# Expert ring loads in the order of freed places, and one-hots moved to a body's first tiles

## The chip, the cores and the metric

One core of one Trainium2 chip runs the whole program. The metric is the device time of one execution in microseconds; a comparison uses the median of several.

## What is computed

Two trunk layers run over 384 tokens (128 context, 256 latent). Each layer ends in a PEER block, a retrieval among 128 x 128 single-neuron experts, and the change lies in that block alone:

```python
def block(xb):
    q = (xb @ wq).reshape(P, PEER_HEADS, 2, D_HALF)
    s = jnp.einsum('phcd,ckd->phck', q, sk)
    sv, si = lax.top_k(s, PEER_TOPK)
    ...
    fv, fi = lax.top_k(cand, PEER_TOPK)
    eidx = jnp.take_along_axis(cidx, fi, axis=-1)
    gate = jax.nn.softmax(fv, axis=-1)
    ue, ve = eu[eidx], ev[eidx]
    act = gelu(jnp.einsum('phkd,pd->phk', ue, xb))
    return jnp.einsum('phk,phkd->pd', gate * act, ve)
```

## The kernel before

For the 256 latent tokens the kernel computes all experts densely. 16 query tiles, 128 u tiles and 128 v tiles of 128 x 1024 floats (512 KB) pass in a fixed sequence of 272 positions through a ring of four places (`ring`, position modulo 4). For the 128 context tokens it gathers rows: GpSimd fetches 256 rows a layer into five buffers (`rows`, L714) and VectorE works them off (`take_row`, L2034 for the first half, L2041 for the second).

**Stages.** After 64 positions at the start (two parts: queries, and the first 48 u tiles) come the `PHASES` of L139 to L145, each a loop over bodies of four tiles, numbered 0 to 3 here. Stage 0 has four bodies of u tiles. Stages 1 and 2 have 16 bodies each with tiles v, u, v, u. Stages 3 and 4 have eight bodies each with four v tiles. The fifth entry of a phase says how many **gates** stand at each tile.

**Kinds.** A tile of kind D is split in two: ScalarE rounds it (`round_tile`, L776) and VectorE subtracts (`rest`, L2015). TensorE then multiplies the two parts (L1425 for a u tile, 24 matmuls; L1495 for a v tile, 12). The ring place of a D tile is free as soon as its rest is done. Kind N (tile 2 of each body in stages 1 to 4) is multiplied whole out of the ring (L1504, 8 matmuls), and its place is free only after that. ScalarE rounds tile e+4 after TensorE has used tile e, since both share a place of the buffer `split`; VectorE does `rest(e+4)` in its piece for tile e.

**Gates.** For a group of eight tokens VectorE builds one-hots (`hots`, L1986, L1990, L1996), TensorE multiplies them (`tokens`, L1487, 16 short matmuls into one of two banks), and VectorE multiplies the bank into the activations (`gate`, L2008). In VectorE's piece for tile k stand, in this order: for each gate of the tile `hots(g + 1)` and `gate(g - 1)`, then `rest`, then `coef_lo` (L2025, the small part of the next body's v coefficients; ScalarE's `coef_hi`, L973, comes first), then the context rows. TensorE does a tile's `tokens` ahead of the tile's product. `tokens` number g needs `hots(g)` and `gate(g - 2)`. So the one-hots that TensorE uses at a gate are built in VectorE's piece of the gate before it. A part's last `gate` stands in the last body's tile 3, behind `rest` and `coef_lo`.

**Loads.** SyncE issues each tile's load in the order of use (`experts`), and each `load` first waits until the ring place is free (`tile_free`). The queue is in order: a load that waits holds the later ones.

Of the kernel before, what the change touches and what calls it, by code (L numbers as in the profile page):

```python
# [42 lines left out]
RING = 4  # L43
# [3 lines left out]
JQ = NK // QT  # L47
TL = T_LAT
GRP = TL // JQ
SEQ_TILES = 16 + NK * 2  # L50
# [66 lines left out]
def dense(n):  # L117

    return n + 1 - (SEQ_TILES if n >= POS["pw1"] else 0)
# [4 lines left out]
START = [("q", j) for j in range(16)] + [("u", j) for j in range(U_START)]  # L124
# [4 lines left out]
class Phase:  # L129
# [8 lines left out]

PHASES = (  # L139
    Phase(64, 4, "uuuu", "NNNN", (2, 2, 2, 2), 1, 16, None, 0, (1, 2, 1, 2)),  # L140
    Phase(80, 16, "vuvu", "DDND", (0, 1, 0, 1), 2, 0, 0, 1, (1, 1, 2, 1)),
    Phase(144, 16, "vuvu", "DDND", (0, 1, 0, 1), 3, 0, 1, 2, (1, 1, 2, 1)),
    Phase(208, 8, "vvvv", "DDND", (1, 1, 1, 1), None, 0, 2, 3, (1, 1, 1, 1)),
    Phase(240, 8, "vvvv", "DDND", (0, 0, 0, 0), None, 0, 3, None, (1, 1, 2, 1)),
)  # L145
KIND = "P" * N_START + "".join(p.kind * p.bodies for p in PHASES)
# [8 lines left out]
def upto(kinds, e):  # L155

    return sum(KIND[:e + 1].count(k) for k in kinds)


def split_v(p):  # L160

    return [k for k in range(4) if p.what[k] == "v" and p.kind[k] != "N"]
# [106 lines left out]
def build_trunk(nc, x_t, small_d, mixer_d, w_tiles, e_u, e_v, u_rows, v_rows, y_t, s_new):  # L269
    ctx = ExitStack()  # L270
    with ctx:
# [60 lines left out]
        def sm(name, a=0, b=None):  # L332
            buf, at = (small, SM) if name in SM else (smallm, MX)
            o, n = at[name]
            return buf[:, o + a:o + (n if b is None else b)]
# [241 lines left out]
        def head_tile(i):  # L577

            if i < 4:
                return smallm[:, i * D:(i + 1) * D]  # L580
            if i < 7:
                return h_sb[:, (i - 4) * D:(i - 3) * D]
            if i == 7:
                return ar(3072 + 2 * T, D)
            return ar(ZP + A_CH * (TS + 2) + (i - 8) * D, D)
# [26 lines left out]
        @block.sync  # L612
        def _(sp):
            def put(n, src, free, count):

                if free is not None:
                    sp.wait_ge(free, count)
                sl = n % RING
                sp.dma_start(ring[:, sl * D:(sl + 1) * D], src).then_inc(w_land[sl], 16)

            def tile_free(l, e):

                if KIND[e] == "P":
                    return lo_pool, RESTS["P"] * l + upto("P", e)
                if KIND[e] == "D":
                    return lo_dve, RESTS["D"] * l + upto("D", e)
                return tile_used, SEQ_TILES * l + e + 1 + SPLIT

            def load(n, src):
                m = n - RING  # L630
                if m < 0:
                    put(n, src, None, 0)
                elif m < N_DENSE0:
                    put(n, src, dense_used, dense(m))
                elif m < POS["pw1"]:
                    put(n, src, *tile_free(0, m - N_DENSE0))
                elif m < POS["peer1"]:
                    put(n, src, dense_used, dense(m))
                else:
                    put(n, src, *tile_free(1, m - POS["peer1"]))  # L640

            def experts(l, wq):

                base = POS["peer%d" % l]
                for k, (kind, j) in enumerate(START):
                    load(base + k, w_tiles[wq + j] if kind == "q" else e_u[l, j])
                for stage in PHASES:
                    u, v = stage.u0, 0
                    for e in range(stage.first, stage.first + 4 * stage.bodies):
                        if stage.what[e % 4] == "u":  # L650
                            load(base + e, e_u[l, stage.uq * JQ + u])
                            u += 1
                        else:
                            load(base + e, e_v[l, stage.vq * JQ + v])
                            v += 1

            sp.dma_start(small[:, :], small_d).then_inc(s_small, 16)
            xd = x_t.rearrange("(c p) t -> p c t", p=P)
            for c in (0, 4):
                sp.dma_start(x3[:, c:c + 4], xd[:, c:c + 4]).then_inc(s_x, 16)  # L660
            for i in range(HEAD_T):
                sp.dma_start(head_tile(i), w_tiles[i]).then_inc(head_land[i // 2], 16)
            half = NMIXER // 2
            for n in range(N_DENSE0):
                load(n, w_tiles[HEAD_T + n])

                if n == POS["in"] + 4:
                    sp.dma_start(smallm[:, 0:half], mixer_d[:, 0:half]).then_inc(s_mixer, 16)
                if n == POS["in"] + 6:
                    sp.dma_start(smallm[:, half:], mixer_d[:, half:]).then_inc(s_mixer, 16)  # L670

            sp.wait_ge(rw_evV, RW_EV[RW_AT[(1, "S", 1)]][1])
            for d in range(2):
                sp.dma_start(s_new[d].rearrange("q p i -> p q i"), sm("s0", d * 256, (d + 1) * 256)
                             .rearrange("p (q i) -> p q i", i=HEAD)).then_inc(s_out, 16)
            experts(0, T_Q0)
            for n in range(POS["pw1"], POS["peer1"]):
                load(n, w_tiles[n - POS["pw1"] + T_PW1])
            experts(1, T_Q1)
            for c in range(0, DC, 2):  # L680
                sp.wait_ge(y_ready, c + 2)
                sp.dma_start(y_t.rearrange("(c p) t -> p c t", p=P)[:, c:c + 2], ph[:, c:c + 2]).then_inc(s_out, 16)
            sp.wait_ge(s_out, 16 * (2 + DC // 2))
# [946 lines left out]
        def _(dve):  # L1630
# [287 lines left out]
            def peer_dve(l):  # L1918
# [82 lines left out]
                def gate(g):  # L2001

                    q, t = g // JQ, slice(g % JQ * GRP, (g % JQ + 1) * GRP)
                    if g % JQ == 0:
                        dve.wait_ge(gelu_done, U0 + (q + 1) * JQ + 2)
                    dve.wait_ge(tok_mm, M0 + g + 3)
                    dst = buf4[:, q % 2, :, t]
                    dve.scalar_tensor_tensor(dst, bank[(7, 4)[g % 2]][:, 0:JQ * GRP].rearrange("p (t j) -> p j t", j=JQ),  # L2008
                                             1.0 / GATE_UP, dst, ALU.mult, ALU.mult).then_inc(mult_done, 1)
# [34 lines left out]
                def row_coefs(n, a, b):  # L2044

                    dve.wait_ge(dots_act, 2 * l + n + 1)
                    dve.scalar_tensor_tensor(row_gate[:, a:b], dots[:, a:b], 1.0 / GATE_UP, routes[:, 2, 0, a:b],
                                             ALU.mult, ALU.mult).then_inc(coef_done, 1)
                    dve.wait_ge(coef_done, 2 * l + n + 1)

                dve.wait_ge(ctx_h, 2 * l + 2)
                g = row = 0
                hots(0)
                for at, stage in enumerate(PHASES):
                    for k in split_v(stage):
                        coef_lo(at, 0, k)
                    if stage.vq == 1:
                        row_coefs(0, 0, FIRST_DOTS)
                    if stage.vq == 2:
                        row_coefs(1, FIRST_DOTS, SLOTS)  # L2060
                    for i in range(stage.bodies):
                        for k in range(4):
                            e = stage.first + 4 * i + k
                            for _ in range(stage.gates[k]):
                                if g + 1 < NK:
                                    hots(g + 1)
                                if g % JQ != 0:
                                    gate(g - 1)
                                g += 1
                            if e + SPLIT < SEQ_TILES and KIND[e + SPLIT] == "D":  # L2070
                                rest(e + SPLIT)
                            if k in split_v(stage) and i + 1 < stage.bodies:
                                coef_lo(at, i + 1, k)
                            if i == stage.bodies - 1 and k == 3 and stage.gq is not None:
                                gate(g - 1)
                            for _ in range(stage.rows[k]):
                                take_row(row)
                                row += 1
                dve.wait_ge(row_used, R0 + N_ROWS)
                dve.tensor_tensor(row_sum[:, 0], row_sum[:, 0], row_sum[:, 1], ALU.add).then_inc(ctx_sum, 1)  # L2080
                for c in range(DC):
                    dve.wait_ge(out_t, 8 * l + c + 1)
                    residual(l, 40, c, bank[6 + c % 2], out_used)

            peer_dve(0)
            dve.wait_ge(out_used, 16)
            norm_dve(1, 0)
# [158 lines left out]
```

## Time and profile before

| what | value |
|---|---|
| median of 3 runs | 2995.14 us (2994.09 to 2998.56) |
| the profiled execution | 2993.03 us, span 2991.2 us |
| TensorE matmul busy | 2586.3 us, 86% of the span |
| VectorE busy | 2202.6 us, 74% |
| ScalarE busy | 873.0 us, 29% |
| GpSimd busy | 1098.6 us, 37% |
| mean granted TensorE clock | 0.934 of full speed |
| chain that ended last, shares | PE 58%, DVE 20%, DMA 12%, issue 4%, ACT 4% |

A busy share is an average over the whole program; stages differ, so the rows below are taken from single stages. PE is TensorE, DVE is VectorE, ACT is ScalarE, POOL is GpSimd and SPq is SyncE's queue of DMA issues.

### The profile page before, as it was taken

Reading aid. Unit: us, or ns where it says so; the run is one execution under the profiler, and the core shown is the slowest. Engines: PE = TensorE matmul, PEld = TensorE weight load, DVE = VectorE, ACT = ScalarE, POOL = GpSimd, SP = SyncE. Lnnn points to the kernel's source line nnn. Section 1 sums busy time; section 2 is a strip of 40 time slices with the busy share of each in tenths; the row PEclk is TensorE's granted clock in tenths of the full one; section 3 lists DMA queues with packets and bytes.
Section 4 is the critical chain, followed back from the end, with each engine's and each line's share of the span. In section 5 each row is a group of like instructions: output and inputs, shape, how many; then the busy total and the mean of one; then the engine's idle time right before and its main releaser. Section 6 shows DMA issues by size and latency. Waiting matters only on the chain.

```text
span 2991.2 us, 55108 instructions
## 1 busy us (share of the span) xinstructions
PE 2586.3 (86%) x21740; PEld 2028.4 (68%) x21740; DVE 2202.6 (74%) x4401; ACT 873.0 (29%) x1447; POOL 1098.6 (37%) x699
## 2 busy tenths in 40 slices
PE   6978888999969988887779898899869989996787
PEld 5937686699856766665457554899747767774465
DVE  2625264489968987887778793699959988897877
ACT  3322221344202222222223322545012222222233
POOL 4400000469614443443225000579424444442233
PEclk8958889999989999998989899999979999998998
DMA  6341311335657887886559224345748888885577
GB/s 252 121 162 65 132 42 58 124 127 181 223 174 275 324 318 292 322 320 247 211 187 397 90 92 141 109 153 177 255 154 324 329 300 318 320 323 210 187 277 273
DMA packets 177596, 641.96 MB, mean 215 GB/s; under 512 B 20512, under 2 KB 22560, under 8 KB 177184
## 3 DMA queue, kind: packets, MB, share of 16 engines
q1 hardware_dynamic: 103712, 371.41, 34.9%
q0 software_dynamic: 73728, 268.47, 25.0%
q8 instruction: 99, 1.62, 0.2%
q14 instruction: 57, 0.47, 0.0%
HBM read 637.96 MB, written 1.84 MB: 214 GB/s over the span
## 4 chain that ended last, share of the span: by engine, by line
PE 58%; DVE 20%; DMA 12%; issue 4%; ACT 4%; POOL 1%; SPq 1%; ACTq 0%; DVEq 0%; POOLq 0%
PE banks L1425 19%; PE banks L1495 10%; DMA ring<-in_e_u 8%; PE banks L1504 6%; PE banks L1108 5%; PE banks L1366 4%; DVE rows L2034 4%; PE banks L1180 3%; DVE split L2015 3%; DVE picks L2041 3%; ACT split L776 3%; DVE hot_i L1986 3%; DVE hot_g L1996 2%; PE banks L1487 2%; DMA ring<-in_w_tiles 2%
## 5 line engine op out<-in xcount | busy, mean ns | idle before, releaser
L1425 PE MATMUL banks<-h_parts,split 128*128 128x256 f32 (+1 forms) x6144 | 831.0, 294 | 11.1 <-POOL h_parts L721 9.7
L1425 PEld LDWEIGHTS banks<-h_parts,split 128*128 128x128 f32 x6144 | 793.5, 193 | 15.4 <-issue 9.1
L776 ACT ACTIVATE split<-ring 128x1024 fp32r<-128x1024 f32 x416 | 437.8, 1053 | 723.2 <-DMA ring<-in_e_u 517.8
L704 POOL TENSOR_TENSOR split<-ring,split 128x1024 fp32r<-128x1024 f32 x128 | 342.4, 2693 | 702.4 <-ACT split L776 701.8
L2015 DVE TENSOR_TENSOR split<-ring,split 128x1024 fp32r<-128x1024 f32 x288 | 351.4, 1220 | 285.5 <-ACT split L776 285.2
L714 POOL DMA_INDIRECT rows<-in_e_v,row_at x256 | 339.0, 1324 | 551.6 <-DVE picks L2041 507.5
L1495 PE MATMUL banks<-split,coef_parts 128*128 128x512 f32 x1920 | 509.3, 420 | 27.8 <-DVE coef_parts L2025 27.8
L714 POOL DMA_INDIRECT rows<-in_u_rows,row_at x256 | 331.9, 1296 | 515.0 <-DVE dots L2034 483.0
L1495 PEld LDWEIGHTS banks<-split,coef_parts 128*128 128x128 f32 x1920 | 379.7, 203 | 117.3 <-DVE coef_parts L2025 31.9
L1487 PEld LDWEIGHTS banks<-hot_g,hot_i 128*128 128x128 f16 x4096 | 123.4, 97 | 338.9 <-DVE hot_g L1996 297.2
L1504 PE MATMUL banks<-ring,coef_whole 128*128 128x512 f32 x768 | 349.7, 598 | 0.0
L1487 PE MATMUL banks<-hot_g,hot_i 128*128 128x32 f16 x4096 | 144.3, 178 | 229.1 <-DVE gated L2008 226.7
L2041 DVE SCALAR_TENSOR_TENSOR picks<-rows,row_gate,picks 128x1024 f32<-128x1024 f32 x252 | 315.7, 1277 | 5.1 <-DMA rows<-in_e_v,row_at 5.1
L2034 DVE CUSTOM_DVE_ANT_0 rows<-rows,h_ctx 128x1024 f32<-128x1024 f32 x256 | 304.4, 1217 | 0.0
L1504 PEld LDWEIGHTS banks<-ring,coef_whole 128*128 128x128 f32 x768 | 141.0, 191 | 141.3 <-issue 140.0
L1986 DVE TENSOR_TENSOR hot_i<-iota_h,routes_t 128x1024 f16<-128x1024 f16 x256 | 175.4, 685 | 7.1 <-PE banks L1487 7.0
L1108 PE MATMUL banks<-h_sb,ring 128*128 128x384 f32 x416 | 141.5, 500 | 2.2 <-ACT h_sb L816 2.2
L973 ACT ACTIVATE coef_parts<-gated 128x256 fp32r (+1 forms) x160 | 65.0, 411 | 264.8 <-PE banks L1495 253.4
L1996 DVE TENSOR_TENSOR hot_g<-hot_j,gate_t 128x256 f16<-128x256 f16 x512 | 126.3, 288 | 8.7
L1433 PE MATMUL banks<-h_plain,ring 128*128 128x256 f32 x512 | 128.2, 407 | 0.0
L1108 PEld LDWEIGHTS banks<-h_sb,ring 128*128 128x128 f32 x416 | 81.4, 196 | 59.6 <-issue 5.3
L1433 PEld LDWEIGHTS banks<-h_plain,ring 128*128 128x128 f32 x512 | 101.7, 204 | 14.4
(281 smaller groups left out, 2765.4 us busy)
## 6 DMA issues: line engine op xcount, KB each, us to landing
ring<-in_e_u SPq DMA_DIRECT2D x256, 512.0 KB, 7.0
ring<-in_e_v SPq DMA_DIRECT2D x256, 512.0 KB, 7.3
ring<-in_w_tiles SPq DMA_DIRECT2D x167, 512.0 KB, 4.5
arena<-in_w_tiles SPq DMA_DIRECT2D x9, 512.0 KB, 16.5
rows<-in_u_rows,row_at POOLq DMA_INDIRECT x256, 6.9
rows<-in_e_v,row_at POOLq DMA_INDIRECT x256, 7.1
smallm<-in_w_tiles SPq DMA_DIRECT2D x4, 512.0 KB, 9.0
x_sb<-in_x_t SPq DMA_DIRECT2D x2, 768.0 KB, 6.7
```

Of the source, the lines that this page charges most:

```text
L704: pool.tensor_tensor(split[:, (2 * p_ + 1) * D:(2 * p_ + 2) * D], ring[:, r * D:(r + 1) * D], split[:, 2 * p_ * D:(2 * p_ + 1) * D].bitcas ...
L714: pool.indirect_dma_start(row_slot(n), None, table, bass.IndirectOffsetOnAxis(ap=row_at[:, s:s + 1], axis=0))\
L776: act.activation(split[:, 2 * p_ * D:(2 * p_ + 1) * D], ring[:, r * D:(r + 1) * D], ACT.Copy)\
L1108: mm = pe.matmul(out, wt(n, c), rhs[c], start=(c == 0), stop=(c == DC - 1))
L1425: mm = pe.matmul(out, part(e, x, c * P, (c + 1) * P), hp4[:, y, c, t0:], start=(c == 0 and x == 0 and y == 0), stop=(c == DC - 1 and x == 1))
L1487: mm = pe.matmul(bank[(7, 4)[s % 2]][:, x * JQ:(x + 1) * JQ], oh_i[:, s % 2, x, :], oh_g[:, s % 2, x, y, :], start=(y == 0), stop=(y == 1))
L1495: mm = pe.matmul(bank[2 * b + hf][:, :], cp4[:, sl, x, b * P:(b + 1) * P], part(e, y, hf * 512, (hf + 1) * 512), start=False, stop=True, s ...
L1504: mm = pe.matmul(bank[2 * b + hf][:, :], coef_whole[:, sl * TL + b * P:sl * TL + (b + 1) * P], ring[:, r + hf * 512:r + (hf + 1) * 512], s ...
L1986: dve.tensor_tensor(pairs(oh_i[:, s]), pairs(iota_h[:, :].unsqueeze(1).to_broadcast([P, GRP, P])), routeT[:, 0, t].unsqueeze(2).to_broadca ...
L2015: dve.tensor_tensor(split[:, (2 * p_ + 1) * D:(2 * p_ + 2) * D], ring[:, r * D:(r + 1) * D], split[:, 2 * p_ * D:(2 * p_ + 1) * D].bitcast ...
L2034: dve.tensor_tensor_reduce(row_, row_, h_ctx[:, :], 1.0, 0.0, ALU.mult, ALU.add, dots[:, s:s + 1]).then_inc(row_used, 1)
L2041: dve.scalar_tensor_tensor(row_sum[:, s % 2], row_, row_gate[:, s:s + 1], row_sum[:, s % 2], ALU.mult, ALU.add).then_inc(row_used, 1)
```

## The change

Three edits. `LOAD_ORDER` sorts the loads of a PEER block by an estimate of when the ring place comes free: one position after an N tile, two and a half positions before the place of a D tile. The gates of stages 1 and 2 go from tiles 1 and 3 to tiles 0 and 1; those of stage 3 from one at each tile to two at tile 0 and one at tiles 1 and 2. A part's last `gate` goes one tile ahead, to the piece after the last gated tile (or stays in tile 3, ahead of `rest`).

```diff
-    Phase(80, 16, "vuvu", "DDND", (0, 1, 0, 1), 2, 0, 0, 1, (1, 1, 2, 1)),
-    Phase(144, 16, "vuvu", "DDND", (0, 1, 0, 1), 3, 0, 1, 2, (1, 1, 2, 1)),
-    Phase(208, 8, "vvvv", "DDND", (1, 1, 1, 1), None, 0, 2, 3, (1, 1, 1, 1)),
+    Phase(80, 16, "vuvu", "DDND", (1, 1, 0, 0), 2, 0, 0, 1, (1, 1, 2, 1)),
+    Phase(144, 16, "vuvu", "DDND", (1, 1, 0, 0), 3, 0, 1, 2, (1, 1, 2, 1)),
+    Phase(208, 8, "vvvv", "DDND", (2, 1, 1, 0), None, 0, 2, 3, (1, 1, 1, 1)),
...
+def place_free(e):
+    return e + 1 if e >= 0 and KIND[e] == "N" else e - 2.5
+
+LOAD_ORDER = sorted(range(SEQ_TILES), key=lambda e: place_free(e - RING))
...
-                            load(base + e, e_u[l, stage.uq * JQ + u])
+                            tiles.append(e_u[l, stage.uq * JQ + u])
...
-                            load(base + e, e_v[l, stage.vq * JQ + v])
+                            tiles.append(e_v[l, stage.vq * JQ + v])
                             v += 1
+                for e in LOAD_ORDER:
+                    load(base + e, tiles[e])
...
+                    closing = min(3, sum(any(stage.gates[k:]) for k in range(4))) if stage.n_g else None
...
+                            if i == stage.bodies - 1 and k == closing:
+                                gate(g - 1)
                             if e + SPLIT < SEQ_TILES and KIND[e + SPLIT] == "D":
                                 rest(e + SPLIT)
                             if k in split_v(stage) and i + 1 < stage.bodies:
                                 coef_lo(at, i + 1, k)
-                            if i == stage.bodies - 1 and k == 3 and stage.gq is not None:
-                                gate(g - 1)
```

In stages 1 to 4 the load order of a steady body becomes tile 0, tile 1, then tile 2 of the body before, then tile 3.

How VectorE's queue moves in stage 1, from tile 3 of one body into tile 0 of the next (`split` is a rest, `hot_i` to `hot_g` the one-hots, `gated` a gate, `ISA rows` a context row). Before:

```order
L1986 TENSOR_TENSOR hot_i<-iota_h,routes_t 128x1024
L1990 TENSOR_TENSOR hot_j<-iota_h,routes_t 128x256
L1996 TENSOR_TENSOR hot_g<-hot_j,gate_t 128x8x32 x2
L2008 SCALAR_TENSOR_TENSOR gated<-banks,gated 128x32x8
L2015 TENSOR_TENSOR split<-ring,split 128x1024
L2034 ISA rows,dots<-rows,h_ctx 128x1024
L2034 ISA dots 128x1
L2015 TENSOR_TENSOR split<-ring,split 128x1024
L2025 TENSOR_TENSOR coef_parts<-gated,coef_parts 128x256
```

Now, at the same place:

```order
L2025 TENSOR_TENSOR split<-ring,split 128x1024
L2044 ISA rows,dots<-rows,h_ctx 128x1024
L2044 ISA dots 128x1
L1996 TENSOR_TENSOR hot_i<-iota_h,routes_t 128x1024
L2000 TENSOR_TENSOR hot_j<-iota_h,routes_t 128x256
L2006 TENSOR_TENSOR hot_g<-hot_j,gate_t 128x8x32 x2
L2018 SCALAR_TENSOR_TENSOR gated<-banks,gated 128x32x8
L2025 TENSOR_TENSOR split<-ring,split 128x1024
L2035 TENSOR_TENSOR coef_parts<-gated,coef_parts 128x256
```

The one-hots that TensorE uses at tile 1 stood ahead of tile 3's rest and now stand behind it and its row.

TensorE's queue in one body of stage 1 (`hot_g` rows are `tokens`, `coef_parts` the v product of tile 0, `h_parts` a u product, `coef_whole` the N tile). Before:

```order
L1495 MATMUL banks<-split,coef_parts 128x512 x12
L1483 ISA
L1484 ISA
L1487 MATMUL banks<-hot_g,hot_i 128x32 x16
L1517 REGISTER_ALU
L1418 REGISTER_ALU
L1425 MATMUL banks<-h_parts,split 128x256 x24
L1531 ISA
L1504 MATMUL banks<-ring,coef_whole 128x512 x4
```

Now:

```order
L1497 MATMUL banks<-hot_g,hot_i 128x32 x16
L1428 ISA
L1538 REGISTER_ALU
L1505 MATMUL banks<-split,coef_parts 128x512 x12
L1493 REGISTER_ALU
L1494 REGISTER_ALU
L1497 MATMUL banks<-hot_g,hot_i 128x32 x16
L1527 REGISTER_ALU
L1428 REGISTER_ALU
L1435 MATMUL banks<-h_parts,split 128x256 x24
L1541 ISA
L1514 MATMUL banks<-ring,coef_whole 128x512 x4
```

Two sets of `tokens` now stand one tile apart, with none ahead of tile 3.

VectorE in stage 3, from tile 3 of one body into tile 0 of the next; `picks` is a context row. Before:

```order
L2015 TENSOR_TENSOR split<-ring,split 128x1024
L2025 TENSOR_TENSOR coef_parts<-gated,coef_parts 128x256
L2041 SCALAR_TENSOR_TENSOR picks<-rows,row_gate,picks 128x1024
L1986 TENSOR_TENSOR hot_i<-iota_h,routes_t 128x1024
L1990 TENSOR_TENSOR hot_j<-iota_h,routes_t 128x256
L1996 TENSOR_TENSOR hot_g<-hot_j,gate_t 128x8x32 x2
L2008 SCALAR_TENSOR_TENSOR gated<-banks,gated 128x32x8
L2015 TENSOR_TENSOR split<-ring,split 128x1024
```

Now:

```order
L2025 TENSOR_TENSOR split<-ring,split 128x1024
L2035 TENSOR_TENSOR coef_parts<-gated,coef_parts 128x256
L2051 SCALAR_TENSOR_TENSOR picks<-rows,row_gate,picks 128x1024
L1996 TENSOR_TENSOR hot_i<-iota_h,routes_t 128x1024
L2000 TENSOR_TENSOR hot_j<-iota_h,routes_t 128x256
L2006 TENSOR_TENSOR hot_g<-hot_j,gate_t 128x8x32 x2
L2018 SCALAR_TENSOR_TENSOR gated<-banks,gated 128x32x8
L1996 TENSOR_TENSOR hot_i<-iota_h,routes_t 128x1024
L2000 TENSOR_TENSOR hot_j<-iota_h,routes_t 128x256
L2006 TENSOR_TENSOR hot_g<-hot_j,gate_t 128x8x32 x2
L2018 SCALAR_TENSOR_TENSOR gated<-banks,gated 128x32x8
L2025 TENSOR_TENSOR split<-ring,split 128x1024
```

The first one-hots behind the rest were for tile 1's `tokens` and are now for the second `tokens` of tile 0 itself.

## Rows read from the trace of the kernel before

**Rows 1.** Timeline, TensorE, whole-tile products opening or closing stages: start us, us, instruction.

```profile
908.09 3.60 PE L1504 MATMUL banks<-ring,coef_whole 128*128 128x512 f32 x8
...
1126.33 3.60 PE L1504 MATMUL banks<-ring,coef_whole 128*128 128x512 f32 x8
...
1395.99 5.38 PE L1504 MATMUL banks<-ring,coef_whole 128*128 128x512 f32 x8
...
1542.01 3.68 PE L1504 MATMUL banks<-ring,coef_whole 128*128 128x512 f32 x8
1563.25 3.59 PE L1504 MATMUL banks<-ring,coef_whole 128*128 128x512 f32 x8
```

**Rows 2.** Waits, stage 1, engines and SyncE's queue: us in total, times, longest us.

```profile
ACT split L776 <- DMA ring<-in_e_u: 114.5, 25, 8.0
...
PE banks L1487 <- DVE gated L2008: 18.2, 14, 2.1
...
SPq L619 <- PE banks L1504: 186.8, 15, 20.3
```

**Rows 3.** The page's DMA issues: count, KB each, median us from issue to landing.

```profile
ring<-in_e_u SPq DMA_DIRECT2D x256, 512.0 KB, 7.0
```

**Rows 4.** Timeline, all engines, one stage 1 body (in brackets: idle before, releaser).

```profile
905.02 3.23 PE L1425 MATMUL banks<-h_parts,split 128*128 128x256 f32 x24
...
908.42 1.06 ACT L776 ACTIVATE split<-ring 128x1024 fp32r<-128x1024 f32 x1 [2.19 <-PE banks L1425]
...
911.52 0.55 PE L1487 MATMUL banks<-hot_g,hot_i 128*128 128x32 f16 x16
...
911.92 3.12 PE L1425 MATMUL banks<-h_parts,split 128*128 128x256 f32 x24
...
918.04 3.11 PE L1425 MATMUL banks<-h_parts,split 128*128 128x256 f32 x24
918.38 1.06 ACT L776 ACTIVATE split<-ring 128x1024 fp32r<-128x1024 f32 x1 [6.13 <-DMA ring<-in_e_u]
...
919.47 1.23 DVE L2015 TENSOR_TENSOR split<-ring,split 128x1024 fp32r<-128x1024 f32 x1 [2.68 <-ACT split L776]
...
920.62 1.22 DVE L2034 CUSTOM_DVE_ANT_0 rows<-rows,h_ctx 128x1024 f32<-128x1024 f32 x1
...
920.99 3.60 PE L1504 MATMUL banks<-ring,coef_whole 128*128 128x512 f32 x8
...
921.76 1.22 DVE L2015 TENSOR_TENSOR split<-ring,split 128x1024 fp32r<-128x1024 f32 x1
...
924.38 0.68 DVE L1986 TENSOR_TENSOR hot_i<-iota_h,routes_t 128x1024 f16<-128x1024 f16 x1
...
926.40 0.56 PE L1487 MATMUL banks<-hot_g,hot_i 128*128 128x32 f16 x16 [1.81 <-DVE gated L2008]
```

**Rows 5.** Timeline, TensorE, stage 3, from tile 3 to tile 1.

```profile
1527.91 3.00 PE L1495 MATMUL banks<-split,coef_parts 128*128 128x512 f32 x12
...
1537.12 0.60 PE L1487 MATMUL banks<-hot_g,hot_i 128*128 128x32 f16 x16 [2.94 <-DVE gated L2008]
...
1537.56 4.19 PE L1495 MATMUL banks<-split,coef_parts 128*128 128x512 f32 x12
```

**Rows 6.** Timeline, TensorE: tokens after a wait, and a lowered u product.

```profile
1028.63 4.42 PE L1425 MATMUL banks<-h_parts,split 128*128 128x256 f32 x24
...
1212.88 0.56 PE L1487 MATMUL banks<-hot_g,hot_i 128*128 128x32 f16 x16 [2.22 <-DVE gated L2008]
...
2388.78 0.56 PE L1487 MATMUL banks<-hot_g,hot_i 128*128 128x32 f16 x16 [1.75 <-DVE gated L2008]
```

**Rows 7.** Windows: stretch, length, each engine's busy us, PEclk (granted clock), DMA share, GB/s.

```profile
1027.50:1033.50 6.00, 5.32 (x43) 5.24 (x44) 5.97 (x12) 0.00 (x0) 2.77 (x3) 0.72 0.97 367
1536.90:1541.70 4.80, 4.58 (x32) 3.63 (x33) 4.14 (x8) 0.00 (x0) 1.14 (x1) 0.66 0.44 121
```

**Rows 8.** Timeline, TensorE, the first product of stage 2.

```profile
1142.39 5.43 PE L1495 MATMUL banks<-split,coef_parts 128*128 128x512 f32 x12 [7.75 <-DVE coef_parts L2025]
```

More of the change, by code:

```diff
@@ L644, in experts @@
                 base = POS["peer%d" % l]
-                for k, (kind, j) in enumerate(START):
-                    load(base + k, w_tiles[wq + j] if kind == "q" else e_u[l, j])
+                tiles = [w_tiles[wq + j] if kind == "q" else e_u[l, j] for kind, j in START]
                 for stage in PHASES:
```

## Prediction

> **What bounds the kernel now.** I read the timeline first, for the distance between whole-tile products: one such product (L1504) stands in every body of stages 1 to 4, so the distance is the body. In stage 1 of the first layer 15 bodies take 1126.33 - 908.09 = 218.2 us, 14.55 us each; in stage 3 seven take 1542.01 - 1395.99 = 146.0, 20.86 each [rows 1]. From the first whole-tile product of stage 1 to the first of stage 4 it is 655.2 us, and there are two layers.
>
> Then the waits of stage 1. ScalarE waits 114.5 us for u tiles to land, while SyncE's queue waits 186.8 us for the whole-tile product [rows 2]. Both are one cause: the load of tile 2 waits for that product, and the loads of tiles 3, 0 and 1, whose places are free by then, stand behind it and leave in one burst. A late landing makes a late rounding, a late rest, late one-hots, and TensorE waits for the gate before its one-hot products (18.2 us in 14 waits) [rows 2]. That is what the load order attacks, and TensorE's own work says what there is to win: one set of `tokens` takes 0.40, a u product 2.95, the whole product 3.43 (908.09 to 911.52), and a v product about 2.9, close to the 3.00 of stage 3 [rows 1, 4, 5]. With two u products and two sets that is 13.0 us a body, 1.5 under the present 14.55.
>
> **Edit 1, the load order.** It adds no instruction. In a steady body the four places come free one after another, as do the four loads in the new order, so nothing is held. A place freed by a rest or a product is needed one body later, less the few microseconds of rounding: 12 to 13 us in the count below, against 7.0 us from issue to landing [rows 3]. I take ScalarE's waits for landings in stages 1 and 2 as gone. At the step from stage 0 to 1 the order also puts a later tile's load ahead of one whose place is free; its rest is done before TensorE frees the next place, so I put nothing down.
>
> **Edit 2, the gates of stages 1 and 2.** The same instructions, in another place, and the place is what counts. The one-hots of tile 1 now stand on VectorE behind the rest and the row of the tile 3 before. That rest needs the rounding, and the rounding needs TensorE to have finished that tile 3. So there is a loop one body long. Its links, counted from the start of the `tokens` of tile 1 [rows 1, 4]:
> - u product of tile 1 starts at 0.40 (911.52 to 911.92);
> - the whole product 2.95 later (918.04 to 920.99), at 3.35;
> - tile 3's u product 3.43 later, at 6.78, and it ends 3.11 later, at 9.89;
> - ScalarE starts rounding 0.17 after that end (908.25 to 908.42), at 10.06; the rest starts 1.09 later (918.38 to 919.47), at 11.15;
> - the context row 1.15 later, at 12.30; the one-hots 1.14 later (920.62 to 921.76), at 13.44;
> - the next `tokens` 2.02 after the one-hots start (924.38 to 926.40), at 15.46.
>
> In that time TensorE has done the `tokens` and the v product of tile 0 by 6.78 + 2.95 + 0.40 + 2.9 = 13.0, and waits 2.4 us. Queued behind the waiting one-hot products is all the rest of the body, so nothing hides it. In the old order the one-hots of tile 1 were built ahead of that rest and this loop did not exist. A body is thus 15.46 us however early the loads are: 0.9 us longer than now. The gain of edit 1 goes into VectorE's idle time.
>
> **Edit 3, the gates of stage 3.** Now tile 0 has two sets, and the second needs one-hots behind the rest of the tile 3 before. The chain from the start of a v product to the `tokens` that follow its rest is in the trace: 1527.91 to 1537.12, 9.21 us [rows 5], with ScalarE's and VectorE's coefficient parts, rest, row, one-hots and gate. In the new body it is run through twice in series: tile 3 to tile 0's second set, and tile 0 to tile 2's set, whose one-hots stand behind tile 0's rest. Tile 0 follows a wait and runs at the lowered clock (4.19 against 3.00, 1.19 more) [rows 5]; the stretch has a mean granted clock of 0.66, between the two levels of 1.2 and 2.4 GHz [rows 7]. The body is 0.44 + (9.21 + 1.19) + 0.40 + 3.43 + 9.21 = 23.9 us. Ahead of the whole product TensorE waits some 3 us again, and a whole product behind a wait took 5.38 against 3.60 [rows 1]; with that the body is 25.7. The wait is nearest to the 2.94 us of rows 5, which lowered the clock, so I take 25.7 and keep 23.9 as the lower end. Now it is 20.9.
>
> **Edit 4, the last gates.** The gate leaves the chain from the last tile 3 into the next stage, but ScalarE's rounding and VectorE's rest and row stay on it, so this is worth one gate, about 0.35 us a step. The load order is worth more there: TensorE waits 7.75 us ahead of stage 2 [rows 8], of which the burst's late landing is a part. By the same links a step from the last whole product to the next stage's first is:
> - stage 1 to 2: 3.43 + 3.11 + 0.17 + 1.09 + 1.15 + 1.14, plus a coefficient part of 0.45, is 10.55; then a v product at the lowered clock (5.43 [rows 8]), less the 0.15 by which a next start precedes a product's end, `tokens` and u: 19.2 us;
> - stage 2 to 3: 10.1 to the end of the row, 1.2 for three coefficient parts and the row weights, one-hots 2.02, `tokens` 0.44, then the chain of 9.21 with 2.4 for the lowered clock, and 0.40: 25.8;
> - stage 3 to 4: whole product 3.43 + 1.8, v product 3.00, 0.17 + 1.09 + 1.15 + 1.2 + 0.45, then two v products (5.43 + 3.00): 20.7.
>
> **The sum.** A layer: 30 x 15.46 = 463.8, 19.2, 25.8, 7 x 25.7 = 179.6 and 20.7 give 709.1 us against 655.2, 53.9 more. Both layers: 107.8, less 0.7 at the step from stage 0 to 1.
>
> **The clock in stages 1 and 2.** No row has a wait of 2.4 us in every body. Of the nine u products behind waits of 1.75 us (the shortest) to 2.22 us (the longest) there, four ran lowered, 4.42 us and more against 3.12 [rows 4, 6], and a stretch around one of them shows a granted clock of 0.72 [rows 7]. The bounds are none and every body: 0 to 60 x 1.30 = 78 us. I take the share of the rows, 4 of 9: 35 us. [...]
>
> Together 107.8 - 0.7 + 35 = 142 us. The profiled execution is 2993.0, which gives 3135; the median of the runs lies 2.1 higher, so **3137 us**.
>
> **Rivals.**
> - *The landings were the bound and their going shows* (chance 0.06). If the one-hots reach TensorE in time, stages 1 and 2 fall to 13.0 us: 60 x 1.5 = 90 us less, some 15 less at the steps, stage 3 as now: 2890 us. It decides if the chain from the end of tile 3 to `tokens` (15.46 - 9.89 = 5.6 us) fits under TensorE's tile 0 (3.3 us). For it: the 114.5 us of waits are real. Against it: 5.6 is a sum of links each seen, of which no link is a landing. The Trainium skill ("Perfetto Trace Analysis", section "Optimization Strategy") advises to find the gap's releaser and make it start sooner, which edit 1 does; that advice taken alone gives this rival.
> - *Stage 3 takes the pair without loss* (0.15): the two chains overlap, its body stays near 20.9, and 2 x 33 us are not lost: 3070.
> - *The clock falls in every body* (0.20): 43 us over the forecast, 3180, and up to 3200 if other products are caught too.
> - *Gain and loss cancel* (0.04): a body of 14.5 in spite of the loop, and stage 3 as in the second rival: about 2995.
>
> The forecast keeps 0.55. The range goes from the second rival to the third, 3060 to 3200; the first and the fourth stay out. Within 0.2% is about what a measurement here can tell from no change. Faster by more: 0.06; within: 0.04; slower: 0.90.
>
> **What would show it.** In the profile after, stage 1: waits of ScalarE for `in_e_u` near nothing, SyncE's long waits for L1504 gone, and in every body one TensorE wait of about 2.4 us ahead of tile 1's `tokens`, with VectorE's wait for the rounding of tile 3 ahead of the rest. Whole products 15.5 us apart, or 16.8 where the u product is lowered. In stage 3 whole products 24 to 26 us apart, with a wait of 5 us or more ahead of tile 0's second set and about 3 ahead of tile 2's. The prediction is wrong if the bodies of stage 1 are under 15 us, or if ScalarE still waits for landings.

## The result and the profile after

The changed kernel is slower: 3174.74 us median (3172.34 to 3175.85) against 2994.61 for the kernel before in the same comparison, a ratio of 1.061 with a 95% interval of 1.0587 to 1.0633. The profiled execution has a span of 3174.0 us, 182.8 more than before. The forecast was 3137 us, with a range of 3060 to 3200.

Where the time went is read from the same distances as [rows 1]: the whole-tile products of TensorE, which are line 1514 now. Timeline of the kernel after; columns are start us, us, instruction:

```profile
911.45 3.60 PE L1514 MATMUL banks<-ring,coef_whole 128*128 128x512 f32 x8
...
1012.32 3.74 PE L1514 MATMUL banks<-ring,coef_whole 128*128 128x512 f32 x8
...
1027.79 3.60 PE L1514 MATMUL banks<-ring,coef_whole 128*128 128x512 f32 x8
...
1044.53 3.60 PE L1514 MATMUL banks<-ring,coef_whole 128*128 128x512 f32 x8
...
1061.36 3.60 PE L1514 MATMUL banks<-ring,coef_whole 128*128 128x512 f32 x8
...
1160.84 3.60 PE L1514 MATMUL banks<-ring,coef_whole 128*128 128x512 f32 x8
...
1453.84 4.91 PE L1514 MATMUL banks<-ring,coef_whole 128*128 128x512 f32 x8
...
1639.56 5.38 PE L1514 MATMUL banks<-ring,coef_whole 128*128 128x512 f32 x8
...
1660.08 3.59 PE L1514 MATMUL banks<-ring,coef_whole 128*128 128x512 f32 x8
```

Fifteen bodies of stage 1 take 1160.84 - 911.45 = 249.4 us, 16.63 each instead of 14.55. Two lengths make up nearly all of them: 15.47 (1012.32 to 1027.79) and 16.83 (1044.53 to 1061.36), the second far more often. Seven bodies of stage 3 take 185.7 us, 26.5 each instead of 20.9. From stage 1 to stage 4 the first layer has 748.6 us instead of 655.2, 93.5 more; the second, read in the same way, has 95.4 more. Together that is 188.9 of the 182.8; the parts outside these stages are 6.1 us shorter in this execution, and no experiment was made on those. The kernel before spreads by more than that from run to run (2983 to 2999 us here).

The waits of stage 1 after the change (engine and line waited for, us in total, times, longest us) answer to [rows 2]:

```profile
ACT split L786 <- PE banks L1435: 120.0, 30, 6.0
DVE split L2025 <- ACT split L786: 53.5, 30, 4.5
...
PE banks L1497 <- DVE gated L2018: 34.1, 15, 2.3
...
SPq L628 <- DVE split L2025: 227.1, 46, 9.5
SPq L628 <- PE banks L1514: 8.8, 14, 0.8
```

No row of ScalarE waiting for a landing is left; it waits for TensorE instead. SyncE's queue hardly waits for the whole-tile product: 8.8 us instead of 186.8. It waits for rests now, 227.1 us in 46 shorter waits, and no landing comes late by it. Yet TensorE's wait ahead of its one-hot products has nearly doubled, to 34.1 us in 15 waits, one in each body.

The chain that ended last tells why. In time order, one body of stage 1 (start us, us, what):

```profile
1056.49 0.56 PE banks L1497 x16
1057.06 4.46 PE banks L1435 x24
1061.52 3.44 PE banks L1514 x8
1064.96 2.89 PE banks L1435 x24
...
1067.95 1.07 ACT split L786
...
1069.04 1.23 DVE split L2025
1070.27 1.13 DVE rows L2044
...
1071.41 0.62 DVE hot_i L1996
...
1072.37 0.49 DVE hot_g L2006 x2
1072.86 0.35 DVE gated L2018
...
1073.33 0.56 PE banks L1497 x16
```

It is the loop of the prediction, link for link: tile 1's `tokens`, u, whole product, tile 3's u, rounding, rest, context row, one-hots, gate, and the next body's `tokens`. The rest that hangs on TensorE's own tile 3 stands ahead of the one-hots that TensorE wants behind the next tile 0.

### The profile page after: what moved, and what is told of

Same layout as the page of the kernel before. It is cut to its first block, busy times and chain, and to the rows that moved or that the text cites. A ratio compares the mean times of both kernels' runs of the same rounds, so it can differ in the third digit from the quotient of the medians.

```text
span 3174.0 us, 55108 instructions
## 1 busy us (share of the span) xinstructions
PE 2678.8 (84%) x21740; PEld 2120.5 (67%) x21740; DVE 2213.3 (70%) x4401; ACT 875.8 (28%) x1447; POOL 1045.0 (33%) x699
## 3 DMA queue, kind: packets, MB, share of 16 engines
q0 software_dynamic: 73728, 268.47, 24.7%
## 4 chain that ended last, share of the span: by engine, by line
PE 61%; DVE 25%; ACT 5%; issue 4%; DMA 3%; POOL 1%; SPq 0%; ACTq 0%; DVEq 0%
PE banks L1435 19%; PE banks L1514 11%; PE banks L1505 8%; PE banks L1118 5%; PE banks L1376 4%; ACT split L786 3%; DVE rows L2044 3%; PE banks L1190 3%; DVE hot_i L1996 3%; DVE hot_g L2006 2%; DVE picks L2051 2%; DVE split L2025 2%; PE banks L1497 2%; DMA ring<-in_w_tiles 2%; DVE gated L2018 2%
## 5 line engine op out<-in xcount | busy, mean ns | idle before, releaser
L1435 PE MATMUL banks<-h_parts,split 128*128 128x256 f32 (+1 forms) x6144 | 921.8, 313 | 11.1 <-POOL h_parts L731 9.8
L1435 PEld LDWEIGHTS banks<-h_parts,split 128*128 128x128 f32 x6144 | 868.7, 210 | 45.9 <-issue 39.7
L724 POOL DMA_INDIRECT rows<-in_e_v,row_at x256 | 321.6, 1256 | 688.2 <-DVE picks L2051 635.2
L1505 PE MATMUL banks<-split,coef_parts 128*128 128x512 f32 x1920 | 522.7, 427 | 30.1 <-DVE coef_parts L2035 30.1
L724 POOL DMA_INDIRECT rows<-in_u_rows,row_at x256 | 297.6, 1162 | 611.2 <-DVE dots L2044 579.8
L1514 PE MATMUL banks<-ring,coef_whole 128*128 128x512 f32 x768 | 378.8, 639 | 0.8 <-DMA ring<-in_e_v 0.8
L1514 PEld LDWEIGHTS banks<-ring,coef_whole 128*128 128x128 f32 x768 | 153.5, 209 | 159.6 <-issue 158.3
L991 ACT ACTIVATE coef_whole<-gated 128x256 f32 (+1 forms) x96 | 40.1, 417 | 263.4 <-PE banks L1514 263.4
```

The source lines that it names most:

```text
L724: pool.indirect_dma_start(row_slot(n), None, table, bass.IndirectOffsetOnAxis(ap=row_at[:, s:s + 1], axis=0))\
L1435: mm = pe.matmul(out, part(e, x, c * P, (c + 1) * P), hp4[:, y, c, t0:], start=(c == 0 and x == 0 and y == 0), stop=(c == DC - 1 and x == 1))
L1505: mm = pe.matmul(bank[2 * b + hf][:, :], cp4[:, sl, x, b * P:(b + 1) * P], part(e, y, hf * 512, (hf + 1) * 512), start=False, stop=True, s ...
L1514: mm = pe.matmul(bank[2 * b + hf][:, :], coef_whole[:, sl * TL + b * P:sl * TL + (b + 1) * P], ring[:, r + hf * 512:r + (hf + 1) * 512], s ...
```

## The experiments

**The load order alone.** The gates and the last gates of the changed kernel are set back.

```diff
-    Phase(80, 16, "vuvu", "DDND", (1, 1, 0, 0), 2, 0, 0, 1, (1, 1, 2, 1)),
-    Phase(144, 16, "vuvu", "DDND", (1, 1, 0, 0), 3, 0, 1, 2, (1, 1, 2, 1)),
-    Phase(208, 8, "vvvv", "DDND", (2, 1, 1, 0), None, 0, 2, 3, (1, 1, 1, 1)),
+    Phase(80, 16, "vuvu", "DDND", (0, 1, 0, 1), 2, 0, 0, 1, (1, 1, 2, 1)),
+    Phase(144, 16, "vuvu", "DDND", (0, 1, 0, 1), 3, 0, 1, 2, (1, 1, 2, 1)),
+    Phase(208, 8, "vvvv", "DDND", (1, 1, 1, 1), None, 0, 2, 3, (1, 1, 1, 1)),
...
-                            if i == stage.bodies - 1 and k == closing:
-                                gate(g - 1)
...
+                            if i == stage.bodies - 1 and k == 3 and stage.gq is not None:
+                                gate(g - 1)
```

> The new load order alone; gates and last gates stand as before the change. Loop theory: the one-hots of tile 1 are built ahead of tile 3's rest again, so the loop of 15.46 us does not exist, and the waits for landings are gone: whole products of stages 1 and 2 some 13.1 us apart (13.0 of TensorE, 13.1 of VectorE work) instead of 14.5 before and 16.6 after; stage 3 near 20.6 as before. 60 x 1.4 = 84 us and some 15 at the steps less than before: about 2895 us. Rival (the new load order itself costs, because tile 2's load now leaves last of four and lands late): slower than before, over 3000 us, with ScalarE or TensorE waiting for landings.

Measured: 2875.26 us, a ratio to the kernel before of 0.958 (0.9562 to 0.96). Timeline of this kernel, TensorE's `tokens` and the whole product of one body:

```profile
1039.10 0.56 PE L1497 MATMUL banks<-hot_g,hot_i 128*128 128x32 f16 x16
...
1042.46 3.60 PE L1514 MATMUL banks<-ring,coef_whole 128*128 128x512 f32 x8
...
1045.90 0.56 PE L1497 MATMUL banks<-hot_g,hot_i 128*128 128x32 f16 x16
```

No wait is written behind the `tokens` rows, and the next whole product starts at 1055.58, 13.12 us later. The windows of this kernel's stages 1 and 3 (stretch, length, busy us of PE, PEld, DVE, ACT, POOL, then PEclk, DMA share, GB/s):

```profile
911.00:1094.00 183.00, 182.56 (x1402) 142.80 (x1401) 181.07 (x337) 61.95 (x97) 95.69 (x71) 1.00 0.98 360
...
1337.00:1478.00 141.00, 106.87 (x757) 73.10 (x758) 112.64 (x209) 30.20 (x47) 31.41 (x28) 0.92 0.65 209
```

In stage 1 TensorE is busy 182.56 us of 183, VectorE 181.07, and the DMA share is 0.98: by this profile three resources are full together. The load order is thus a gain of 4.2% by itself, and the other edits turn it into a loss. The bodies and steps of stages 1 and 2 came out as expected; the time is 20 us under the 2895 expected, some 8 of them in stage 3 (20.15 us a body) and the rest outside the stages, where nothing was followed.

**The gates alone.** The loads go back to the order of use.

```diff
-LOAD_ORDER = sorted(range(SEQ_TILES), key=lambda e: place_free(e - RING))
+LOAD_ORDER = range(SEQ_TILES)
```

> The new gates and last gates, loads in the order of use as before the change. Loop theory: both loops meet. Tile 3's load leaves only after the whole product (6.8 us after tile 1's one-hot products start) and lands some 8 us later, so the rest of tile 3 comes at 15 instead of 11, and the body is 0.40 + 2.95 + 3.43 + 0.3 + 8.1 + 1.1 + 1.15 + 1.14 + 2.02 = 20.6 us, near 22 with the u product at the lowered clock: 60 x 7 = 420 us over the kernel before and more in stage 3, about 3450 us. Rival (the one-hots' place costs all of the difference and the load order is without effect either way): about 3175 us, as after the change.

Measured: 3456.62 us, a ratio of 1.152 (1.1487 to 1.1546). Whole products of stages 1 and 2 lie mostly 19 to 21 us apart, those of stage 3 mostly some 30.7. Chain of this kernel in stage 1, from the end of a whole product:

```profile
1042.43 0.33 SPq L628
...
1042.80 4.97 DMA ring<-in_e_u
...
1047.84 1.07 ACT split L786
...
1048.93 1.23 DVE split L2025
1050.16 1.14 DVE rows L2044
...
1053.22 0.61 PE banks L1497 x16
1053.83 5.30 PE banks L1435 x24
1059.13 3.67 PE banks L1514 x8
```

The whole product frees the place, the load of tile 3 behind it lands, and rest, row and one-hots follow: the old loop through the loads and the new one through the gates run in series. The landing took 5.0 us, less than the 8.1 put into the expectation; the lowered u product (5.30) took more. To the kernel before, the bodies of stages 1 and 2 lost 339 us where 420 were expected, and those of stage 3 lost 136 where the expectation leaves some 35 to all the rest. So the time, 7 us from the 3450 expected, agrees in part by luck. The chain of stage 3 was not followed in this run. The load order is worth 282 us (3456.6 to 3174.7) with the new gates and 119 (2994.6 to 2875.3) with the old.

**Stage 3 set back alone.**

```diff
-    Phase(208, 8, "vvvv", "DDND", (2, 1, 1, 0), None, 0, 2, 3, (1, 1, 1, 1)),
+    Phase(208, 8, "vvvv", "DDND", (1, 1, 1, 1), None, 0, 2, 3, (1, 1, 1, 1)),
```

> The whole change, but stage 3 keeps one gate at each tile. Loop theory: whole products of stage 3 go from 26.5 us apart back to 20.6, 14 x 5.9 = 83 us less than the changed kernel, stages 1 and 2 stay at 16.6: about 3092 us. Rival (stage 3 is slow by its loads or by what stages 1 and 2 leave behind): under 30 us less than the changed kernel, above 3145 us.

Measured: 3079.54 us, a ratio of 1.026 (1.0229 to 1.0292), 95 us under the changed kernel. The whole products of stage 3 lie 20.5 us apart again and those of stages 1 and 2 still 16.8. The bodies of stage 3 make 83 us of the 95, as expected, and the step into stage 3 some 5 more (22.6 us against 24.7 in the first layer); the rest lies outside the stages and was not followed. Stage 3's pair of gates costs what its two chains say, and the rival is out.

**Matmuls put into the wait.** Nothing is taken away; 12 matmuls a body are added, whose results are overwritten.

```diff
+                            if stage.gates[k] and stage.what[k] == "u" and stage.kind[k] == "D":
+                                pe.wait_ge(gelu_done, val(i, stage.n_u, U0 + stage.uq * JQ + stage.u0 + n + 1))
+                                rest_ready(e, stage.kind, i)
+                                for c in range(DC // 2):
+                                    for x, y in PARTS:
+                                        pe.matmul(bank[(6, 5)[n % 2]][:, 0:TL], part(e, x, c * P, (c + 1) * P),
+                                                  hp4[:, y, c, T_CTX:], start=True, stop=True)
                             for _ in range(stage.gates[k]):
```

> The changed kernel with 12 more u matmuls on TensorE ahead of tile 1's one-hot products in stages 1 and 2 (and nothing left out): their results are overwritten by the product that follows. They take about 1.5 us out of the wait of 2.3 us. Clock theory: with the wait down to 0.8 us the u product runs at the full clock, the loop stays 15.46 us, so whole products stand 15.5 us apart instead of 16.6: 60 x 1.15 = 69 us less, about 3105 us, although TensorE does 768 matmuls more. Rival (the u product of tile 1 is slow for another reason, such as what lies in its buffers, or the added matmuls lengthen the loop): 16.6 us or more apart, 3175 us or above.

Measured: 3086.0 us, a ratio of 1.028 (1.0247 to 1.0317), 89 us less than the changed kernel with more work. Timeline of this kernel, TensorE, tiles 1 and 2 of a body (L1528 are the added matmuls):

```profile
1033.79 1.59 PE L1528 MATMUL banks<-h_parts,split 128*128 128x256 f32 x12
1036.22 0.56 PE L1497 MATMUL banks<-hot_g,hot_i 128*128 128x32 f16 x16 [0.84 <-DVE gated L2025]
1036.63 3.12 PE L1435 MATMUL banks<-h_parts,split 128*128 128x256 f32 x24
1039.59 3.60 PE L1514 MATMUL banks<-ring,coef_whole 128*128 128x512 f32 x8
```

The u product behind the wait takes 3.12 us, the `tokens` still wait for the gate, now 0.84, and all bodies of stages 1 and 2 but one in each layer lie 15.3 to 15.4 from the next. So the 16.83 is loop plus clock: the loop stays, and the clock's part is gone. By the two profiles stages 1 to 4 are 76 us shorter.

**One link taken out of the loop.** The context row of tile 3 goes into tile 0's piece, behind the one-hots, with the same number of rows in a body.

```diff
-    Phase(80, 16, "vuvu", "DDND", (1, 1, 0, 0), 2, 0, 0, 1, (1, 1, 2, 1)),
-    Phase(144, 16, "vuvu", "DDND", (1, 1, 0, 0), 3, 0, 1, 2, (1, 1, 2, 1)),
+    Phase(80, 16, "vuvu", "DDND", (1, 1, 0, 0), 2, 0, 0, 1, (2, 1, 2, 0)),
+    Phase(144, 16, "vuvu", "DDND", (1, 1, 0, 0), 3, 0, 1, 2, (2, 1, 2, 0)),
```

> The whole change, but in stages 1 and 2 the context row of tile 3 is done in tile 0's piece, behind the one-hots (two rows in tile 0, none in tile 3). Loop theory: the loop loses exactly that link, 15.46 - 1.14 = 14.3 us, and with TensorE's wait down from 2.3 to 1.1 us the u product keeps the full clock: 14.3 instead of 16.6 apart, 60 x 2.3 = 138 us less than the changed kernel, about 3037 us. Rival (VectorE's total work or the gates' nearness sets the body): the same work in another order gives the same 16.6, within 20 us of 3175 us.

Measured: 3025.32 us, a ratio of 1.010 (1.0065 to 1.013), 1% slower than the kernel before. Timeline of this kernel, TensorE, one body:

```profile
1047.00 3.60 PE L1514 MATMUL banks<-ring,coef_whole 128*128 128x512 f32 x8
...
1057.83 0.56 PE L1497 MATMUL banks<-hot_g,hot_i 128*128 128x32 f16 x16 [1.13 <-DVE gated L2018]
1058.24 3.11 PE L1435 MATMUL banks<-h_parts,split 128*128 128x256 f32 x24
...
1061.18 3.60 PE L1514 MATMUL banks<-ring,coef_whole 128*128 128x512 f32 x8
```

Whole products lie 14.2 us apart (14.18 in this body) behind the first body of a stage, 1.27 less than the loop of 15.47, of which 1.14 is the row. The wait is down to 1.13 us, and the u product behind it keeps the full clock. The 149 us to the changed kernel hold both, the link and the clock. VectorE does the same work; what counts is only where it stands. The rival is out.

**The loop opened from TensorE's side.** TensorE does a tile's `tokens` behind its product in stages 1 to 3. Run with all of the change, and with the load order alone.

```diff
-                            for _ in range(stage.gates[k]):
-                                tokens(i, s)
-                                s += 1
+                            if at == 0:
+                                for _ in range(stage.gates[k]):
+                                    tokens(i, s)
+                                    s += 1
...
                                 whole_values(e, whole.index(k))
+                            if at > 0:
+                                for _ in range(stage.gates[k]):
+                                    tokens(i, s)
+                                    s += 1
```

> The whole change, with the one-hot products of stages 1 to 3 behind their tile's product on TensorE. Loop theory: in stages 1 and 2 the chain of 5.6 us from the end of tile 3 to tile 1's one-hot products is covered by tiles 0 and 1 (6.3 us), the loop is open and the body falls from 16.6 to VectorE's 13.1 and 13.35 us although the gates stand where the change put them; in stage 3 tile 0's pair still waits some 3 us, body 17 to 18. About 2865 us, like the load order alone with a faster stage 3. Rival (gates that stand close together cost by themselves, through the two banks and the double buffer): bodies of 15 us or more, above 2960 us.

Measured with all of the change: 2833.18 us, a ratio of 0.946 (0.9425 to 0.95). Two whole products of stage 1:

```profile
1071.57 3.68 PE L1514 MATMUL banks<-ring,coef_whole 128*128 128x512 f32 x8
...
1084.68 3.68 PE L1514 MATMUL banks<-ring,coef_whole 128*128 128x512 f32 x8
```

Stage 1 has 13.1 us a body and stage 2 up to 13.35, with the gates where the change put them. Stage 3 alternates between 18.2 and 19.3 in most bodies, over the expected 17 to 18, since its second set still waits 3.08 us and the products behind it mostly run lowered (4.4 us and more). The time is even so 32 us under the 2865 expected; the steps between stages and the parts outside them, for which the expectation has no term, are some 9 us shorter each than in the changed kernel. The 342 us to the changed kernel are what one order on TensorE is worth there.

> The load order alone (old gates, old last gates), and on TensorE in stages 1 to 3 a tile's one-hot products behind the tile's product instead of ahead of it. Loop theory: every chain from a rest to one-hot products gets one product more of cover. Stages 1 and 2 stay at 13.1 and 13.35 us a body, since VectorE is full there; stage 3, where the chain of 6.2 us from the end of a v product to the next but one's one-hot products met 3.3 us of cover, now has 6.3 and falls from 20.5 to VectorE's own work, 3 x 1.14 + 3 x 0.33 + 4 x 1.2 + 4 x 1.8 = 16.4 us. That is 14 x 4.1 = 57 us less than with the load order alone: about 2818 us. Rival (stage 3 is held by the clock or by the splitting itself, not by that chain): within 15 us of the load order alone, 2860 us or above.

Measured with the load order alone: 2811.18 us, a ratio of 0.938 (0.9344 to 0.9423), the fastest of all. Window of its stage 3, columns as above:

```profile
1342.00:1455.00 113.00, 100.09 (x757) 67.36 (x756) 111.07 (x209) 31.72 (x48) 31.42 (x28) 1.00 0.78 256
```

VectorE is busy 111.07 us of 113, a body has 16.35 us (the first 15.04), and the granted clock is 1.00 where the load order alone had 0.92. So the chain from rest to one-hots held stage 3 in the kernel before too, by its waits and by the clock that fell behind them.

## Why the prediction was right, and which term was off

- **The load order** was right: ScalarE's waits for landings are gone. What the edit is worth without the gates, 13.1 us a body, was the count of the first rival, and the first experiment measured it.
- **The loop of stages 1 and 2** was right: 15.46 us worked out, 15.47 between 1012.32 and 1027.79, with a wait of 2.27 where 2.4 was expected. Two experiments changed the loop, and both moved the body as its links say.
- **Stage 3** was near: 25.7 worked out, 26.5 measured. The second set waits 5.80 us and tile 2's set 2.95, as expected; the products behind them took up to 5.47 and 6.53 us, where the prediction used 4.19 and 5.38.

```profile
1521.45 0.61 PE L1497 MATMUL banks<-hot_g,hot_i 128*128 128x32 f16 x16 [5.80 <-DVE gated L2018]
...
1532.37 0.60 PE L1497 MATMUL banks<-hot_g,hot_i 128*128 128x32 f16 x16 [2.95 <-DVE gated L2018]
1532.81 6.38 PE L1514 MATMUL banks<-ring,coef_whole 128*128 128x512 f32 x8
```

  These are from the timeline of the kernel after. The two layers of stage 3 are 2 x 6 = 12 us over the sum.
- **The steps between stages** were near: 19.1, 24.7 and 20.5 us in the first layer and 18.3, 25.4 and 19.1 in the second, against 19.2, 25.8 and 20.7. What the last gates alone are worth was not isolated; at 0.35 us a step it would drown in the spread of the runs.
- **The clock in stages 1 and 2** is the term that was mis-sized. "I take the share of the rows, 4 of 9: 35 us" failed. In the profile after, TensorE waits 60 times ahead of a u product there, and in 52 the product ran lowered, 4.4 to 4.6 us against 3.12 for the other eight. At some 1.36 a time that is 71 us. One of the eight and one of the 52 (timeline of the kernel after, TensorE, the `tokens` behind the wait and the u product):

```profile
1024.43 0.56 PE L1497 MATMUL banks<-hot_g,hot_i 128*128 128x32 f16 x16 [2.27 <-DVE gated L2018]
1024.84 3.11 PE L1435 MATMUL banks<-h_parts,split 128*128 128x256 f32 x24
...
1056.49 0.56 PE L1497 MATMUL banks<-hot_g,hot_i 128*128 128x32 f16 x16 [2.27 <-DVE gated L2018]
1056.91 4.61 PE L1435 MATMUL banks<-h_parts,split 128*128 128x256 f32 x24
```

  Stages 1 and 2 have a mean granted clock of 0.91, where the kernel before had 0.98 to 1.00. Windows of stage 1, columns as above, first before and then after the change:

```profile
908.00:1126.00 218.00, 198.83 (x1501) 153.41 (x1500) 192.41 (x356) 65.14 (x104) 99.01 (x74) 0.99 0.87 318
...
911.00:1160.00 249.00, 214.92 (x1499) 173.25 (x1498) 197.90 (x364) 66.29 (x104) 86.39 (x75) 0.91 0.83 283
```

  The share was also miscounted: the trace of the kernel before has ten waits of 1.75 to 2.22 us there, not nine, so it gives 4 of 10 and 31 us. The share was taken from a kernel in which such waits came at changing lengths and distances; here one of nearly the same length comes in every body. Why that made 4 of 10 into 52 of 60 was not tested. The time came out at the third rival, 3180, to which the prediction gave a chance of 0.20; the forecast of 3137 was 38 us short. The Trainium skill ("TensorE: Matmul & The Clock Gate", section "HAM oscillation") describes a loop in which a wait longer than these brings the clock down in each pass; that waits of 2.27 us do so in most bodies is shown by this trace alone.

The sum, for both layers: the forecast had 142.1 us. The bodies of stages 1 and 2 took 35.1 more, nearly all of it the clock, and those of stage 3 11.7 more; the steps took 4.3 less. The prediction counted the first layer of the kernel before twice (655.2 us), but the second took 651.6, which adds 3.6. Outside the stages it was 5.4 less than forecast (6.1 less instead of 0.7). Together that is 182.8 us, by which the span grew.

## What to carry to other kernels

When two engines feed each other, write down the order on both and look for a loop one body long; its length is the sum of its links, and an earlier load shortens it only if a landing is one of them. Moving an instruction to an idle place in its own queue can put it behind a wait on the very engine that needs it. And an edit that removes a real wait may show nothing, or a loss, in company with another: measure each alone, since here one was worth 4.2% and the other turned that into a loss of 6.1%.

## What was not expected of the hardware

A wait of some 2.3 us does not always lower TensorE's clock. In stage 3 of the kernel before, 12 waits of 2.27 to 2.30 us ahead of tile 3 all left the product at 3.0 us, as in this row of its timeline, whose product is in [rows 5]:

```profile
1527.50 0.56 PE L1487 MATMUL banks<-hot_g,hot_i 128*128 128x32 f16 x16 [2.29 <-DVE gated L2008]
```

After the change, waits of 2.27 to 2.35 us in stages 1 and 2 lowered it in most bodies. The length of a wait alone does not tell; what decides between the two cases was not settled here. In two experiments a shorter wait ended it: with 0.84 us, where matmuls were added, and with 1.13 us, where the loop has a link less, the granted clock of stage 1 was 1.00. Shorter is no guarantee either: the kernel before has a wait of 1.75 us whose u product ran lowered. With the added matmuls TensorE did 768 matmuls more in 89 us less.
